# Reordering loads, adds and sample steps at the start of a two-layer decoder trunk

**Profile.** How to read it: one execution, slowest core, us unless ns; L and a number is a source line. 1 busy time by engine, 2 the same in 40 slices (tenths; PEclk the granted TensorE clock), 3 DMA queues, 4 the chain that set the end, 5 groups by cost and what they waited for, 6 DMA issues and landing times.

```text
span 1763.8 us, 28937 instructions; the slowest of 8 cores (1751.0 to 1763.8 us)
## 1 busy us (share of the span) xinstructions
PE 1707.4 (97%) x10964; PEld 826.5 (47%) x10964; DVE 843.6 (48%) x1480; ACT 557.5 (32%) x971; POOL 165.2 (9%) x263
## 2 busy tenths in 40 slices
PE   6898999999999999999999999999999999999997
PEld 2454454444445455444444445444444444444444
DVE  4555666564432422332487775656445224134246
ACT  3764766544111011011212214555431110110144
POOL 2322212011101000000100000110100000000000
PEclk9999999999999999999999999999999999999998
DMA  9984478868464614420630003695947122231013
GB/s 186 207 157 111 110 110 123 139 111 132 62 95 75 105 19 78 72 37 1 108 49 3 1 1 55 90 172 99 146 82 108 27 32 51 37 42 31 1 50 143
DMA packets 108805, 143.59 MB, mean 81 GB/s; under 512 B 7248, under 2 KB 78544, under 8 KB 107232
## 3 DMA queue, kind: packets, MB, share of 16 engines
q0 software_dynamic: 93552, 116.76, 42.1%
q1 hardware_dynamic: 13152, 22.45, 4.2%
q10 hardware_dynamic: 1968, 2.54, 0.4%
HBM read 226.84 MB, written 14.58 MB: 137 GB/s over the span
## 4 chain that ended last, share of the span: by engine, by line
PE 86%; DMA 7%; ACT 3%; DVE 2%; issue 1%; POOL 1%; SPq 0%; DVEq 0%; ACTq 0%; POOLq 0%
PE pb L711 84%; DMA xT<-x_t 2%; DMA W<-cv 2%; DMA xT<-wk_x 1%; DMA W<-wq_x 1%; PE pb L995 1%; ACT hA L1413 1%; DMA xT<-wv_x 1%; PE pb L1082 0%; DVE xT L1973 0%; PE pb L1104 0%; ACT W L1522 0%; SPq L504 0%; DMA W<-W 0%; PE pb L1292 0%
## 5 line engine op out<-in xcount | busy, mean ns | idle before, releaser
L711 PE MATMUL pb<-hA,slots 128*128 128x512 bf16 x3920 | 857.2, 379 | 1.4 <-DVE hA L1930 0.7
L711 PEld LDWEIGHTS pb<-hA,slots 128*128 128x128 bf16 x3920 | 380.9, 98 | 456.7 <-issue 6.0
L711 PE MATMUL pb<-W,slots 128*128 128x512 bf16 (+2 forms) x1760 | 364.7, 367 | 0.4 <-DVE W L2261 0.4
L2261 DVE TENSOR_TENSOR W<-W,pb 128x512 bf16<-128x512 f32 x168 | 115.5, 688 | 456.9 <-PE pb L711 428.3
L1688 ACT ACTIVATE W<-pb 128x512 f32<-128x512 f32 x168 | 100.2, 597 | 649.6 <-PE pb L711 649.5
L711 PEld LDWEIGHTS pb<-W,slots 128*128 128x128 bf16 x1760 | 166.8, 98 | 186.2 <-issue 0.6
L2282 DVE TENSOR_TENSOR xT<-xT,pb 128x512 f32<-128x512 f32 x248 | 169.1, 686 | 109.4 <-PE pb L711 109.4
L711 PE MATMUL pb<-slots,hA 128*128 128x512 bf16 x640 | 145.8, 382 | 0.6 <-ACT sm L1435 0.3
L1930 DVE SCALAR_TENSOR_TENSOR hA<-xT,prm,W 128x512 bf16<-128x512 f32 x128 | 87.7, 746 | 45.1 <-ACT W L1429 45.1
L1973 DVE TENSOR_TENSOR xT<-xT,pb 128x512 f32<-128x512 f32 x128 | 83.6, 682 | 44.8 <-PE pb L711 44.5
L711 PEld LDWEIGHTS pb<-slots,hA 128*128 128x128 bf16 x640 | 61.0, 98 | 74.4 <-issue 7.2
(11 more groups left out here) (279 smaller groups left out, 1245.8 us busy)
## 6 DMA issues: line engine op xcount, KB each, us to landing
W<-cv POOLq DMA_DIRECT2D x24, 512.0 KB, 10.5
slots<-w_gate POOLq DMA_DIRECT2D x12, 768.0 KB, 10.1
slots<-w_up POOLq DMA_DIRECT2D x12, 768.0 KB, 13.8
slots<-w_down POOLq DMA_DIRECT2D x6, 1536.0 KB, 22.2
y_t<-xT SPq DMA_DIRECT2D x7, 1024.0 KB, 3.9
W<-ckt POOLq DMA_DIRECT2D x12, 512.0 KB, 17.2
hA<-ckt POOLq DMA_DIRECT2D x12, 512.0 KB, 22.1
xT<-x_t POOLq DMA_DIRECT2D x5, 1024.0 KB, 17.4
```

Source lines behind the costliest of these rows:

```text
L711: inst = p.e.matmul(out, lhsT=l, rhs=r, start=start and i == 0, stop=stop and i == n - 1)
L2261: p.e.tensor_tensor(out=act[:, f - g_first(g), t, :], in0=silu_buf(p, l), in1=bk(("u", l, f, t))[:, :], op=ALU.mult).then_inc(*T.tick("v_a ...
```

**Starting point.**

- median of 3 runs: 1766.08 us (1763.95 to 2048.62)
- profiled execution: 1765.31 us
- span of the slowest core in it: 1763.8 us
- spans of the eight cores: 1751.0 to 1763.8 us
- granted TensorE clock, mean of each core: 0.992 to 0.995
- TensorE (PE) busy: 1707.4 us, 97%
- VectorE (DVE) busy: 843.6 us, 48%
- ScalarE (ACT) busy: 557.5 us, 32%
- chain that ended last: PE 86%, DMA 7%, ACT 3%, DVE 2%

**Task.**

```python
for layer in range(2):
    h = rmsnorm(x, norm_mix[layer])
    if layer % 2 == 0:
        p = h @ w_in_even                       # 1024 -> 3 * 512
        za = p[..., :512] * sigmoid(p[..., 512:1024]); zb = p[..., 1024:]
        ya = silu(layernorm(causal_dwconv(za, hist_a, conv_a_w, conv_a_b)))   # 31 taps
        yb = multiscale_pool(zb, hist_b, pos0, pool_b_w, pool_b_scale)        # windows 2, 4, 8, 16
        x = x + concat([ya, yb]) @ w_out_even
    else:
        ...
    h = rmsnorm(x, norm_x[layer])
    q = (h @ wq_x[layer]).reshape(n, t, 4, 256)          # 4 heads, 256 memory rows
    a = softmax(einsum('nthd,nmhd->nhtm', q, k) / 16)
    x = x + einsum('nhtm,nmhd->nthd', a, v).reshape(n, t, 1024) @ wo_x[layer]
    h = rmsnorm(x, norm_ffn[layer])
    x = x + (silu(h @ w_gate[layer]) * (h @ w_up[layer])) @ w_down[layer]   # 2816 wide
y = rmsnorm(x, norm_final)
```

**Change tried.** In the first part of the kernel, GpSimd issues the load of the first half of the second tile's x behind its first shifted copies, no longer ahead of them. ScalarE takes the squares of that tile out of the first tile's input part and does them between its pooled outputs and its convolution outputs. VectorE's additions of the second tile's output projection no longer alternate with the third tile's pooling: all eight come behind the pooling and the sample's convolution. In both layers the sample's cache value 7 is asked for ahead of the first feed-forward unit's weights, the sample's first attention step is run at block 2 and no longer at block 3, and block 17 has two steps where it had three, so that one step more is left for behind the blocks.

```diff
--- before.py
+++ after.py
@@ -34,7 +34,7 @@
 
 
 def steps_of(b):
-    return (0, 0, 0, 2, 4)[b] if b < 5 else 2 if b < 15 else 3
+    return (0, 0, 1, 2, 3)[b] if b < 5 else 3 if b in (15, 16) else 2
 
 
 def mixer_part(b):
@@ -523,7 +523,6 @@
                 e.dma_start(out=Win[0][:, k:k + 4], in_=win_e[0, :, k:k + 4]).then_inc(*T.land("d_win0" if k else "d_win0a", 0))
             for c in (1, 2, 3):
                 e.dma_start(out=Win[c], in_=win_e[c]).then_inc(*T.land("d_win%d" % c, 0))
-            e.dma_start(out=xT[1][:, 0:4, :], in_=x_t[1, :, 0:4, :]).then_inc(*T.land("d_xt1", 0))
             e.memset(ones_ln[:], 1.0 / 512.0)
             e.memset(ones_row[:], 1.0)
             e.memset(zaH[:], 0.0)
@@ -532,6 +531,8 @@
             e.iota(ii, pattern=[[1, 16]], base=1, channel_multiplier=0).then_inc(*T.tick("p_const", "all"))
             for half in range(2):
                 put_z4(p, 0, half, (2, 3), "d_zp%d")
+                if half == 0:
+                    e.dma_start(out=xT[1][:, 0:4, :], in_=x_t[1, :, 0:4, :]).then_inc(*T.land("d_xt1", 0))
             p.wait_ge("d_z41", (0, 1, 3))
             p.wait_ge("d_zp1", (0, 3, 3))
             e.dma_start(out=memT, in_=mem_t[:, :, :]).then_inc(*T.land("d_mem", 0))
@@ -653,10 +654,10 @@
             pool_cache(p, l, "q", 3)
             for n in range(NS):
                 pool_cache(p, l, "k", n)
-            for n in range(7):
+            for n in range(8):
                 pool_cache(p, l, "v", n)
             pool_gu(p, l, 0)
-            for n in range(7, 13):
+            for n in range(8, 13):
                 pool_cache(p, l, "v", n)
             pool_gu(p, l, 1)
             for n in range(13, NS):
@@ -1012,7 +1013,7 @@
                     pe_fold_v(p, l, heads[0], 0)
                 if b >= 2:
                     transposed((b - 2) // 4, (b - 2) % 4)
-                if b == 3:
+                if b == 2:
                     p.wait_ge("v_h", (x, S))
                 if l and b == 2:
                     pe_ss(p, 1, 1)
@@ -1307,7 +1308,12 @@
             p.wait_ge("d_prm", 0)
             act_in(p, 0)
             act_pooly(p, 0, (0, 1, 2))
-            act_conv(p, 0, (0, 1))
+            act_sq_part(p, 1, 2)
+            act_sq_part(p, 1, 3)
+            act_conv(p, 0, (0,))
+            act_sq_part(p, 1, 0)
+            act_sq_part(p, 1, 1)
+            act_conv(p, 0, (1,))
             act_rstd(p, "mix0", 1)
             act_pooly(p, 0, (3,))
             act_conv(p, 0, (2, 3))
@@ -1485,8 +1491,6 @@
                 if c or t:
                     p.wait_ge("v_za", (t, c - 1) if c else (t - 1, 3))
                 e.activation(out=tmp0, in_=bk(("ev", t, c, "g"))[:, :], func=AF.Sigmoid).then_inc(*T.tick("a_sig", (t, c), frees=("ev", t, c, "g")))
-                if t == 0 and c == 3:
-                    act_sq_part(p, 1, 2)
                 if c == 0 and t:
                     act_ln(p, t - 1)
                 p.wait_ge("m_even", (t, c, "z"))
@@ -1499,9 +1503,6 @@
                     act_lny(p, t - 1)
                 if c == 1 and t == 3:
                     next(sample)
-                if t == 0 and c >= 2:
-                    for s in ((0, 1), (3,))[c - 2]:
-                        act_sq_part(p, 1, s)
 
         def act_in_sample(p):
             b = bk("evs")
@@ -1848,8 +1849,7 @@
             dve_kv(p, 0, 0)
             dve_kv(p, 0, 1)
             for t in (1, 2):
-                if t == 1:
-                    dve_out(p, "m0", 0)
+                dve_out(p, "m0", t - 1)
                 if t == 2:
                     dve_ln_sample_var(p, "a", aS[3])
                 dve_h(p, "mix0", t + 1)
@@ -2013,8 +2013,8 @@
                 p.wait_ge("v_zh", (t, "out"))
             for g in (range(1, 4) if t else (3,)):
                 dve_pool(p, t, g)
-                if t >= 2:
-                    dve_out(p, "m0", t - 1, ((0, 2), (2, 4), (4, 8))[g - 1])
+                if t == 3:
+                    dve_out(p, "m0", 2, ((0, 2), (2, 4), (4, 8))[g - 1])
             e.tensor_copy(out=zbH[:], in_=zb[:, :, 512:527]).then_inc(*T.tick("v_zbh", t))
 
         def dve_lnvar(p, t):
```

**Estimate beforehand.** The prediction took TensorE, busy 97% of the span, to bound the kernel. Its savings of 3 + 1.9 + 3.5 + 1.8 = 10.2 us off 1766 gave 1755.9, forecast as 1756 us, between 1750 and 1764.

**Effect.** The edit hardly moved the run time (+0.26%).

The changed kernel takes 1770.29 us, the median of 20 runs, against 1766.26 us of 20 runs of the kernel before: the ratio is 1.0026, with a 95% interval of 1.0014 to 1.0037. By the ratio that is 4.6 us slower, where 10 us faster was forecast.

A forecast was written before the change was run, and what follows sets the result against it.

The forecast's parts named there:

- The sample's values: TensorE's 5.9 us of waits in four places: one more value asked for ahead of weights, one step moved back; 3.5 us saved.
- The other half of that step: In the sample's attention: one step is moved back, counted within the 3.5 us saved from waits for values.
- The start: Second tile's projection starts about 3 us sooner, not 4.9, since the same bytes must land; key weights move by the same.
- The part about the gate: At the start: the gate of the first tile's last chunk no longer waits for the second tile's squares; no separate size.
- The way to a loss that the forecast named: Second tile's x lands late, its norm and projection start some 6 us later, key weights follow: 1765 us, or 1768.
- The adds behind the pooling: Fourth tile's squares begin at about 161.6 us, not 163.51, with the adds behind the sample's convolution; 1.9 us saved.
- The query weights: TensorE's 2.1 us of waits for query weights: the first buffer's reload is asked for a block sooner; 1.8 us saved.

**Why the prediction was wrong.**

The forecast was 1756 us, between 1750 and 1764, as a sum of four savings of 3, 1.9, 3.5 and 1.8 us; measured was a loss of 4.6 us (1770.29 against 1766.26 us; ratio 1.0026). The main cause is the place in GpSimd's queue of one load, value 7 of the sample's cache: asked for ahead of the first feed-forward unit's weights, it costs 10.4 us, for with that load put back behind the weights the kernel took 1760.62 us (ratio 0.9967), and with that move alone made in the kernel before it took 1779.21 us (1.008). The second cause is the start, 6.7 us: with it put back the kernel took 1765.3 us (0.9988). VectorE's adds behind the pooling gained (put back alone, 4.6 us slower, ratio 1.0052), and so did the sample's attention steps (put back alone, 4.8 us slower, 1.0053), and weren't enough. (The four parts, each put back alone, sum to a loss of 7.7 us; measured is 4.6, within what such differences carry, 3 to 4 us each.)

**The sample's values (forecast: 3.5 us saved).** This step failed, in its direction. The forecast was that one value more, asked for ahead of 1.5 MB of weights, would shorten TensorE's waits for values. (The first unit's weights are two loads of 512 KB, so 1 MB.) Value 7 did arrive sooner, 7.1 us after it was asked for and not 11.5. But it was hardly the one that was late: in the kernel before, TensorE waited for value 8 in both layers of every core, 1.1 to 3.1 us, and for value 7 in three places, 1.4 us on the slowest core and 0.2 us twice. And the move had a price. GpSimd issues in program order, and value 7 has to wait until value 2, in the same buffer, has been read. So the value went out 0.7 us sooner (369.75 against 370.42 us), and the weights 4.5 us later (370.27 against 365.74 us). Values 8 and 9 were then asked for right behind the weights, as late as ever, and had 1 MB before them that used to be nearly through: the weights landed at 386.15 us and not at 376.41, and the two values 4.6 and 5.8 us later than before. On the slowest core TensorE waited for them 5.1 us in layer 0 and 2.9 us in layer 1. With value 7 put back the slowest core has no such wait at all, so these 8.0 us, with the multiplications behind them at the lower clock (8.34 us for 32 of them in layer 0, where that kernel needs 7.08), are most of the 10.4 us.

The other half of that step, one sample step fewer in block 17, was right. With the loads in their old order and the later step kept, three waits of 1.1 to 2.0 us were left in all eight cores, none of them for value 8; with the steps put back and value 7 in its new place, TensorE waited 8.3 and 7.1 us for value 8 in the block. The Trainium skill, "Perfetto Trace Analysis", section "Tensor Engine Instruction (MATMUL, LD_WEIGHTS)", calls the execution queues of VectorE, ScalarE and GpSimd strictly first in, first out; the trace agrees: GpSimd sat idle for 22.30 us ahead of value 7's load, and the weights' loads follow right behind it.

**The start (forecast: 3 us saved).** This step failed too. It said that the second tile's projection would start 3 us sooner, and on the mean of the eight cores it started 4.1 us later (61.2 against 57.1 us). The part about the gate was right: the last chunk's gate ran at 40.65 us instead of 44.44, and the first convolution half began at 45.05 instead of 46.91. But the forecast never followed the squares to their new place. ScalarE does those of the second half first, then a convolution output, then those of the first half, at 53.07 us, although that half had landed at about 45.3. TensorE's sums begin with the first half and stand ahead of its second convolution half, so it was idle for 5.59 us. With all four squares ahead of the convolution outputs and the loads left in the new order, the kernel took 1766.98 us, 4.9 us less, and the projection started at 58.7 us.

The forecast also had the key weights move up with the copies. They didn't: on the mean of the eight cores SyncE's second copies were issued 1.2 us sooner, landed 2.1 us later, and the load behind them went out at 54.0 us, before at 51.9. The wait of 4.91 us from which this step was reckoned was that of the slowest core, where x landed at 42.5 us; on most others it landed earlier, from 35.9 us on, and there was less to gain. The copies' delay comes with the place of the x load and not with the squares, for it stayed with all four squares first (54.2 us) and went with the start put back (51.2 us). The likely reason is that the 1 MB of x, taken out of an early place in the queue, is now moved beside the copies; between 40 and 60 us the DMA engines were busy for nearly all of the time in both kernels (0.95 before and 0.98 after, mean of the cores) and moved 233 and then 253 GB/s. The load of x alone at its old place wasn't tried. The way to a loss that the forecast named, a late landing of x, had the place right and the cause wrong: the first half of x landed at 45.3 us and its squares waited until 53.07 for ScalarE.

**The adds behind the pooling (forecast: 1.9 us saved).** The forecast was that the fourth tile's squares would begin 1.9 us sooner, once the sample's convolution no longer stood behind eight adds. The mechanism was right and the size was too small: 6.9 us on the mean of the eight cores (15.3 to 8.4 us for the stretch), 4.6 us by the time with the adds put back. The term took the end of the output projection as the earliest start of the squares, and they began 2.4 us before it (162.70 us, the projection ends at 151.17 + 13.97 = 165.14). It also left out that the sample's sums, too, came up from 2.58 us of idle TensorE to none, and that with less idle time the clock stayed at its upper level, so that eight sums took 1.89 us and not 3.56. That row of 3.56 us was in the profile before.

**The query weights (forecast: 1.8 us saved).** The wait was 2.1 us and is gone, as forecast. But new waits took its place: 2.8 us in two places for a folded value-weight output of ScalarE, and 1.7 us in layer 1 for its norm factor (0.7 and 0.3 us before). With the steps put back these waits were gone and those for the query weights back (5.2 us on the slowest core), so both belong to the steps. In layer 1 the first half of the attention takes 76.3 us instead of 74.4. A likely reason is that the sample's query now holds a PSUM bank one block longer; no run tried that. So the term was wrong by about its own size, and the gain of the steps lies in block 17.

**The sum.** The terms were added as if a wait removed on one core were time removed from the kernel. Over the eight cores the changed kernel ends only 0.9 us later on the mean, but the time is the slowest core's, and waits for loads fall unevenly: in layer 0 core 7 waited 5.6 us for values, and core 1 not at all. Over all their executions, the slowest core ended 19.6 us behind the fastest in the changed kernel and 11.4 us with value 7 put back.

**What to carry to other kernels.**

In a queue that issues in order, moving a load ahead of another also moves its wait ahead: ask when its buffer comes free, and what goes out later for it. When a consumer sums pieces in order, work out in which order its pieces are made ready before moving them, and what stands behind it on the same engine. Before counting a saved wait, look up which load the waiting instruction needed, and on how many cores; here it was mostly value 8, and the line moved value 7.

**What the runs showed of the hardware that was not expected.**

- The two cores of a neighbouring pair (0 and 1, 2 and 3, and so on) differ in how long they wait for loads. With value 7 added alone to the kernel before, cores 0 to 7 took 1765.4, 1778.8, 1757.6, 1771.3, 1773.2, 1758.9, 1763.4 and 1777.1 us: in each pair one core is 13.4 to 14.3 us behind the other, and its waits for values are 5.7 to 7.4 us longer. Which of the two is behind changes from one execution to the next.
- A short idle stretch costs twice. In the stretch of the fourth tile's norm, the work behind waits of 2.58 and 3.15 us ran at the lower clock level (3.56 us for eight sums), and with 1.23 us of idle time it ran at the upper one (1.89 us). With the adds put back, waits of 2.59 and 3.15 us and eight sums of 3.57 us were there again.
- Copies issued 1.2 us sooner landed 2.1 us later (mean of the eight cores), with 1 MB of x asked for a few microseconds ahead of them, in a stretch where the DMA engines were busy for 0.98 of the time.
